# Norms by chunk, new orders at the convolution and the experts, a cache copy in eight parts, and transposes for the modulation rows

### Which function is being tuned?

```python
mod = silu(c) @ w_ada[i] + b_ada[i]          # six vectors of 1024 per sequence: sh1, sc1, g1, sh2, sc2, g2
h = rmsnorm(x, g_mix) * (1 + sc1) + sh1
y = nsa_mixer(h) if i == 0 else conv_mixer(h)
x = x + g1 * y
h = rmsnorm(x, g_ffn) * (1 + sc2) + sh2
f = (silu(h @ w_g) * (h @ w_u)) @ w_down     # layer 0; in layer 1: top 2 of 8 such experts, weighted
x = x + g2 * f
```

### What does the change do?

1. Modulation rows are turned by 4 transposes of 18 columns; DVE adds bias, high and low parts, in four folds of half a layer, after steps 6 and 18 and within `modulation`.
2. Norms 1 to 3: PE's sums of squares are put between the matmuls of the stage before. Norms 1 and 2: the first tile or two of the next stage are split earlier, `norm_split` multiplies, shifts and splits chunk by chunk. A one-column Sqrt ahead of `deviation` and a one-column Silu ahead of the experts load their tables early.
3. Convolution: its split buffers now lie where the FFN's lay, `convrows` lies below them. `w_conv_out` is streamed by halves of depth, both column halves each. DVE's order is written out; the state's transposes move to tile 2, the tail's into tile 15, the tail's copies behind norm 3.
4. Router: logits are made as 8 x 288, copied and turned; token rows are split earlier on DVE; the picking matrix comes before the clears and has its own semaphore `s_picked`.
5. The second round's If is nested in the first's; ACT and PE load the count before the experts.
6. The sliding cache is copied in eight parts, released by FFN tiles 4, 8, ... 32.

```diff
+        convrows = conv_sb("convrows", [18, 2048], F32)
+        conv_sb("conv_gap", [128, 1120], F32)
         chi = conv_sb("chi", [128, SPLIT_F, SLOT])
         clo = conv_sb("clo", [128, SPLIT_F, SLOT])
-        convrows = conv_sb("convrows", [18, 2048], F32)
...
-            for rnd in (1, 2):
-                with sp.If(c > SLOTS_E * rnd):
-                    experts(rnd)
+            with sp.If(c > SLOTS_E):
+                experts(1)
+                with sp.If(c > SLOTS_E * 2):
+                    experts(2)
...
+            for b in range(NB):
+                g.wait_ge(s_tile_done, 2 * (SPLIT_AT_F + 4 + 4 * b))
+                g.dma_start(O[7][0, b:b + 1, 0:508].rearrange("b r k g d -> b (r k g d)"),
+                            A["cache_win_kv"][0, b:b + 1, 4:512].rearrange("b r k g d -> b (r k g d)")).then_inc(s_stored, 16)
...
             def deviation(n):
+                a.activation(warm, C("eps"), ACT.Sqrt)
                 a.wait_ge(s_ss_done, n + 1)
...
-            norm(1)
-            for i in range(1, TILES_F):
+            a.wait_ge(s_group_pv, 4)
+            squares(1, range(3))
+            ffn_hi(0)
+            ffn_hi(1)
+            squares(1, range(3, DC))
+            deviation(1)
+            scale_shift(1)
+            for i in range(2, TILES_F):
                 ffn_hi(i)
+                if i == 39:
+                    squares(2, range(4))
...
-            norm(2)
+            conv_hi(0)
+            squares(2, range(4, DC))
             a.dma_start(strow, A["state_conv"][0].rearrange("b j d -> (b j) d")).then_inc(s_state_in, 16)
+            deviation(2)
+            conv_hi(1)
+            scale_shift(2)
...
+            def fold(q):
+                lay, r = q // 2, slice(24 * (q % 2), 24 * (q % 2) + 24)
+                v.wait_ge(s_mod_turned, 6 * q + 6)
+                m = modT[:, lay].rearrange("p v c s -> p (v c) s")[:, r]
+                rows = ps[:, 2, 0:432].rearrange("p (c s) -> p c s", s=18)
+                link(v.tensor_tensor(m, rows[:, :, 0:9], b_adaT[:, lay, r].unsqueeze(2).to_broadcast([128, 24, 9]), ALU.add))
+                v.tensor_tensor(m, m, rows[:, :, 9:18], ALU.add).then_inc(s_mod_half, 1)
...
+            def norm_split(n, xh, xl, half=None):
...
+                for c in range(DC + 1):
+                    if c < DC:
+                        v.tensor_tensor(nT[:, c, :], xT[:, c, :], rstd[:], ALU.mult).then_inc(s_xhat_ready, 1)
+                        v.wait_ge(s_xhat_ready, 8 * n + c + 1)
...
+                        link(v.tensor_tensor(nS, nS, modT[:, lay, k + 1, c, 1:9].unsqueeze(2).to_broadcast([128, NB, NT]), ALU.mult))
+                        ins = v.tensor_tensor(hS, nS, modT[:, lay, k, c, 1:9].unsqueeze(2).to_broadcast([128, NB, NT]), ALU.add)
+                        ins.then_inc(s_h_chunk if c < 7 else s_h_sample, 1)
+                    if c:
+                        d = c - 1
+                        v.wait_ge(s_h_prompt, 8 * n + d + 1)
...
+                        link(v.tensor_copy(xh[:, d, :], hT[:, d, :]))
+                        v.tensor_tensor(xl[:, d, :], hT[:, d, :], xh[:, d, :].bitcast(F32), ALU.subtract).then_inc(s_h_split, 1)
+                        if half and d == 3:
+                            half()
...
+            residual(0, 2, from_wo, range(3))
             ffn_lo(0)
+            ffn_lo(1)
+            residual(0, 2, from_wo, range(3, DC))
+            norm_split(1, hTh, hTl)
+            for i in range(2, TILES_F):
                 ffn_lo(i)
+                if i == 38:
+                    residual(0, 5, from_dn, range(4))
...
             conv_lo(0)
+            residual(0, 5, from_dn, range(4, DC))
+            norm_split(2, cTh, cTl, lambda: conv_lo(1))
+            conv_lo(2)
...
+            for i in range(3, 7):
+                conv_lo(i)
+            for c in range(4):
+                inner(c)
+            conv_lo(7)
+            outer(0)
+            conv_lo(8)
+            outer(1)
+            outer(2)
+            conv_lo(9)
+            outer(3)
+            for i in range(10, 13):
+                conv_lo(i)
+            for c in range(4, 8):
+                inner(c)
+            conv_lo(13)
+            outer(4)
+            outer(5)
+            conv_lo(14)
+            outer(6)
+            outer(7)
+            conv_lo(15)
...
                 for b in range(4):
-                    o = ((k % 12) * 4 + b) * 9
-                    ins = mm(ps[:, 2, o:o + 9], modrow[:, 128 * b:128 * b + 128], C("fold", 18), 0, 1)
+                    o = ((k % 6) * 4 + b) * 18
+                    ins = pe.transpose(ps[:, 2, o:o + 18], modrow[:, 128 * b:128 * b + 128], ident[0:18, 0:18])
...
+                    if nd[done] >= 3:
+                        norm(1, (nd[done] - 3,))
...
+                    if t == 40:
+                        norm(2, range(4))
...
+            for kc in range(DC):
+                pe.wait_ge(s_h_prompt, 24 + kc + 1)
+                ins = mm(ps[0:8, 7, 0:NTOK], wr[:, kc, :], hT[:, kc, :], kc, DC)
+            ins.then_inc(s_lgT_done, 1)
...
+            to_tokens(hT, (0, 1))
+            pe.wait_ge(s_lgT_taken, 1)
+            for t, (t0, m) in enumerate(TOK):
+                ins = pe.transpose(ps[0:m, 7, 288 + 8 * t:296 + 8 * t], lgT[:, t0:t0 + m], ident[0:8, 0:8])
+            ins.then_inc(s_logits_done, 1)
+            to_tokens(hT, range(2, 6))
...
-                pe.wait_ge(s_gather_ready, g + 1)
+                pe.wait_ge(s_picked, g + 1)
```

More of the change, by code:

```diff
@@ L267, in trunk @@
         peb = small[:, 44:46]
+        warm = small[:, 60:61]
+        lgT = actM[0:8, 0, 0:NTOK]
         mx4, sm4 = smp[:, 296:300], smp[:, 300:304]
@@ L457, in trunk @@
         T_CO = len(stream)
-        for ch in range(2):
-            pair(A["w_conv_out"][0], ch * 512)
+        for h in range(2):
+            for ch in range(2):
+                stream.append([(0, 128, quarter(A["w_conv_out"][0], 512 * h, ch * 512, 4, 512), 4)])
         T_MOE = len(stream)
@@ L843, in _ @@
             norm(3)
+            a.wait_ge(s_lgT_done, 1)
+            a.activation(lgT, ps[0:8, 7, 0:NTOK], ACT.Copy).then_inc(s_lgT_taken, 1)
+            for i in range(6):
+                a.wait_ge(s_rows_done, i + 1)
+                t, h = i // 2, i % 2
+                m = TOK[t][1]
+                a.activation(hNh[0:m, t, 512 * h:512 * h + 512], ps[0:m, i, :], ACT.Copy).then_inc(s_rows_hi, 1)
             a.wait_ge(s_logits_shift, 1)
             a.activation(lg[:], lg[:], ACT.Exp).then_inc(s_logits_exp, 1)
+            a.activation(warm, C("eps"), ACT.Silu)
             def gathered(g):
@@ L1315, in _ @@
             v.wait_ge(s_group_o, 4)
-            residual(0, 2, from_wo)
-            norm(1)
             def ffn_lo(i):
@@ L1366, in _, with inner @@
             v.wait_ge(s_state_taken, 1)
-            for c in range(DC):
-                for i in {0: range(2, 8), 2: (8,), 4: range(9, 14)}.get(c, ()):
-                    conv_lo(i)
+            def inner(c):
                 k = 3 * (c // 4) + 2
@@ L1581, in _, with norm @@
             pe.wait_ge(s_x_ready, 8)
-            def norm(n):
-                for c in range(DC):
+            def norm(n, cs=range(DC)):
+                for c in cs:
                     if n and c == 0:
@@ new lines, in _ @@
+            for i in range(12, TILES_C):
+                half, ch = (i - 12) // 2, i % 2
+                pe.wait_ge(s_lo_ready, 2 * (SPLIT_AT_C + i + 1))
+                if i == 13:
+                    pe.wait_ge(s_u_ready, 8)
+                for q in range(4):
+                    kc = 4 * half + q
+                    if i == 15 and q == 2:
+                        norm(3, range(4))
+                    if i == 15 and q == 3:
+                        pe.wait_ge(s_tail_ready, 1)
+                        for c in range(DC):
+                            ins = pe.transpose(ps[0:18, 1 + c // 4, 128 * (c % 4):128 * (c % 4) + 128], tail[:, c, :], ident)
+                            if c % 4 == 3:
+                                ins.then_inc(s_tail_turned, 1)
+                    pe.wait_ge(s_z_ready, kc + 1)
+                    for b in range(4):
+                        ins = split_mm(ps[:, 4 * ch + b, 0:NTOK], *w_block(chi, clo, i, q, b), zTh[:, kc, :], zTl[:, kc, :],
+                                       kc == 0, kc == 7)
+                ins.then_inc(s_tile_done, 2)
```

209 lines of the change are left out of this document (97 added, 112 removed).

### Where does the old version spend its time?

The page is one execution under the profiler, slowest core; times in us unless marked ns, Lnnn a source line. Parts: engine busy times, 40 slices in busy tenths (PEclk is TensorE's granted clock), DMA queues, the critical chain, the costliest instruction groups (busy, mean ns, idle before and its releaser), DMA issues.

```text
span 2182.8 us, 31266 instructions
## 1 busy us (share of the span) xinstructions
PE 1990.5 (91%) x10717; PEld 1579.6 (72%) x10717; DVE 1524.8 (70%) x2040; ACT 1181.0 (54%) x1338; POOL 32.6 (1%) x58
## 2 busy tenths in 40 slices
PE   5988899888689999978779999999999999999993
PEld 3655534655569999978658888888888888888882
DVE  6656620576525444355679898998989899998984
ACT  4545400244213333242267777878777787887761
POOL 0000000200200000000000000000000000000000
PEclk9999999889999999989879999999999999999996
DMA  9878713400877444434159999999999999999960
GB/s 302 286 273 304 270 62 97 130 1 20 272 211 285 162 170 167 162 117 136 60 187 345 351 337 348 356 363 341 342 353 338 349 352 362 334 352 348 340 247 24
DMA packets 259723, 537.68 MB, mean 246 GB/s; under 512 B 14877, under 2 KB 51973, under 8 KB 259367
## 3 DMA queue, kind: packets, MB, share of 16 engines
q1 hardware_dynamic: 253906, 516.14, 67.0%
q0 software_dynamic: 3520, 17.64, 2.4%
q10 hardware_dynamic: 2196, 2.61, 0.4%
HBM read 533.32 MB, written 11.35 MB: 250 GB/s over the span
## 4 chain that ended last, share of the span: by engine, by line
PE 79%; DVE 8%; issue 4%; SPq 3%; ACT 2%; DMA 1%; DVEq 0%; ACTq 0%; POOL 0%; PEldq 0%
PE ps L2149 14%; PE ps L1561 13%; PE ps L2114 9%; PE ps L2116 9%; PE ps L2115 9%; PE ps L1955 5%; PE ps L1957 5%; PE ps L1956 5%; SPq L547 2%; PE ps L2062 2%; DMA ring<-in_w_ada 1%; PE ps L2098 1%; DVE alo L928 1%; PE ps L1614 1%; PE ps L1846 1%
## 5 line engine op out<-in xcount | busy, mean ns | idle before, releaser
L1503 DVE TENSOR_TENSOR wlo<-ring,whi 128x1024 fp32r<-128x1024 f32 x672 | 797.3, 1222 | 84.3 <-ACT whi L879 59.1
L879 ACT ACTIVATE whi<-ring 128x1024 fp32r<-128x1024 f32 x672 | 707.3, 1062 | 210.6 <-PE ps L2116 130.6
L2114 PE MATMUL ps<-whi,XTh 128*128 128x512 f32 x896 | 355.3, 397 | 4.4 <-DVE wlo L1503 4.4
L2116 PE MATMUL ps<-whi,XTl 128*128 128x512 f32 x896 | 350.5, 391 | 0.0
L2115 PE MATMUL ps<-wlo,XTh 128*128 128x512 f32 x896 | 350.4, 391 | 0.0
L2114 PEld LDWEIGHTS ps<-whi,XTh 128*128 128x128 f32 x896 | 168.7, 188 | 37.6 <-issue 4.8
L2116 PEld LDWEIGHTS ps<-whi,XTl 128*128 128x128 f32 x896 | 168.7, 188 | 36.6
L1322 DVE TENSOR_TENSOR flo<-ring,fhi 128x2048 fp32r<-128x2048 f32 x42 | 96.3, 2292 | 138.0 <-ACT fhi L669 138.0
L2115 PEld LDWEIGHTS ps<-wlo,XTh 128*128 128x128 f32 x896 | 169.0, 189 | 32.1
L669 ACT ACTIVATE fhi<-ring 128x2048 fp32r<-128x2048 f32 x42 | 80.4, 1915 | 174.6 <-PE ps L1957 174.6
L928 DVE TENSOR_TENSOR alo<-ring,ahi 128x2048 fp32r<-128x2048 f32 x48 | 109.4, 2281 | 62.4 <-ACT ahi L662 62.2
(11 more groups left out here) (358 smaller groups left out, 3081.6 us busy)
## 6 DMA issues: line engine op xcount, KB each, us to landing
ring<-in_w_moe_gu SPq DMA_DIRECT2D x224, 1024.0 KB, 6.7
ring<-in_w_moe_down SPq DMA_DIRECT2D x112, 1024.0 KB, 7.2
ring<-in_w_ada SPq DMA_DIRECT2D x48, 1024.0 KB, 8.2
ring<-in_w_ff_gu SPq DMA_DIRECT2D x28, 1024.0 KB, 5.5
ring<-in_cache_cmp_kv SPq DMA_DIRECT2D x128, 128.0 KB, 2.6
ring<-in_w_ff_down SPq DMA_DIRECT2D x14, 1024.0 KB, 5.0
ring<-in_cache_sel_kv SPq DMA_DIRECT2D x96, 128.0 KB, 2.5
ring<-in_w_conv_in SPq DMA_DIRECT2D x12, 1024.0 KB, 5.0
```

The costliest lines, as they stand in the source:

```text
L879: a.activation(whi[:, i % SPLIT, c0:c0 + HALF], ring[:, (T_MOE + i) % RING, c0:c0 + HALF], ACT.Copy).then_inc(s_split_hi, 1)
L1503: v.tensor_tensor(wlo[:, i % SPLIT, c0:c0 + HALF], ring[:, (T_MOE + i) % RING, c0:c0 + HALF], whi[:, i % SPLIT, c0:c0 + HALF].bitcast(F32) ...
L2114: pe.matmul(out, XTh[:, kc, :], hi, start=kc == 0, stop=False)
L2116: ins = pe.matmul(out, XTl[:, kc, :], hi, start=False, stop=kc == 7)
```

### How long did it take before?

| | us |
|---|---|
| median of 3 runs (lowest to highest) | 2181.61 (2178.82 to 2182.03) |
| profiled execution | 2184.45 |
| its span, first to last instruction | 2182.8 |
| PE busy, PEld busy | 1990.5, 1579.6 |
| DVE busy, ACT busy | 1524.8, 1181.0 |
| mean granted clock of PE | 0.958 |
| bytes moved by DMA | 537.7 MB, mean 246 GB/s |

### What happened to the run time?

Run time went down by 2.2%.

The changed kernel takes 2132.68 us (median of 4 runs, 2130.66 to 2136.55) where the kernel before took 2180.22 (4 runs): a ratio of 0.9779, with an interval of 0.9764 to 0.9794. The forecast was 2146.5 us with a range from 2136 to 2161.

What follows compares the result with a forecast made beforehand. PE was taken as full in the FFN and experts, losing time only where stages hand over. Savings of 3.9 + 4.0 + 4.5 + 10.5 + 7.3 + 5.0 = 35.2 us gave a median of 2146.5 us, range 2136 to 2161.

Steps and rivals of the forecast that it cites:

- an unchanged 126.8 us an expert: Expert loop: a sign that the forecast is right, each expert still taking 126.8 us after the change.
- Attention output to FFN: From the output projection to the first FFN matmul: PE starts sooner, 4.0 us saved, bounds 1 to 6.
- Convolution end to experts: From the convolution's end to the first expert matmul: 48.5 becomes 41.2 us, 7.3 saved, bounds 2 to 13.
- The end: After the last share: one skipped If less (3.7 us) and a table load under the sums, 5.0 us saved.
- Modulation rows: Folds before the attention: 4 transposes a step instead of 4 two-pass matmuls, 3.9 us saved, bounds 1 to 5.
- FFN to convolution: From the FFN's end to the first convolution matmul: 16.9 us becomes 12.4, 4.5 saved, bounds 1 to 6.
- the convolution: Convolution stage: the new order cuts PE's waits, 122.0 us becomes 111.5, 10.5 saved, bounds 7 to 13.
- the cache's parts: Sliding cache copy beside the FFN: eight parts spread over tiles 4 to 32 cost nothing.
- The clock: Rival, chance 0.15: with shorter gaps PE may stay at 2.4 GHz, 8 us more saved, 2138.5 us.
- VectorE's chunk chain: Rival, chance 0.15: at both norms a chunk takes 2.4 us instead of 1.5, PE loses 13 us, 2159.5.
- The If and the Silu: Rival, chance 0.10: the nested If saves nothing (3.7 us) and the table loads stay (2.6 us), 2153 us.
- bound by transfers: Rival, chance 0.03: weight transfers at 334 GB/s hold up the experts, 41 us slower, 2187.5; decides below 335.6 GB/s.

Runs made afterwards that it cites:

- the padded one: The changed kernel with idle PE gaps filled by small matmuls of two constants into a free PSUM bank: 2128.58 us, ratio 0.9748.

### Why was the prediction wrong?

**The step that failed** is in its first paragraph: of the experts' 1014.1 us PE is busy for 1005.8, "there only fewer PE instructions help, and the diff removes none from those loops". The 8.3 us between the two numbers were never asked for. They stand in one row of the groups by line, behind one releaser, and the Silu took them away (two runs, both directions). The Silu was in the sum, as 1.28 us for "the table load at 1112.53"; that row was one of eight of its kind. The right term was 8.5 in place of nothing. With it the sum is 43.7 of the 47.5 us, and the forecast 2138.0, inside its range. The sign "an unchanged 126.8 us an expert" failed with it: it is 125.7.

**Terms that were mis-sized.** Attention output to FFN: 5.0 at the upper of each code's two clock levels (46.6 us in three kernels with the old code, 41.6 in the changed one), not 4.0; the 6.7 of the table holds 1.7 of the clock's chance. The 2.4 us from the reciprocal to PE came out as 2.6, and the deviation starts 0.7 us behind the sums, not 0.95; PE's clock, for which I took 0.4 off, cost 0.1 at most: the FFN is 2.15 us longer, and its four sums are 2.06. Convolution end to experts: 8.6, not 7.3; logits to gather took 10.0 (10.3 predicted) and gather to the first expert 11.25 (11.3), but the router ran partly at full clock, 5.5 us and not 6.5. The low parts of the token rows did not go under the exponential and the position matmuls: they stand on the chain, 3.58 us, and those two run under them. The end: 5.8 for 5.0, since of the two stalls of 7.4 us together 2.81 are left, 4.6 less where I took 3.7, and the deviation's load is away. Modulation rows: some 5.5 for 3.9, with chance as large as the difference.

**Steps that held.** FFN to convolution 4.7 for 4.5, the convolution 111.1 us for 111.5 with gaps of 0.5 and 1.2 us (against the 124.2 us of three other profiles of the old code the gain is 13.1, not 11.0), one stall instead of two at the end, and the cache's parts at nothing against the kernel before. But that last value hid two of some 6.6 us with opposite signs: the sooner FFN would have cost them with one piece, and the parts give them back.

**The rivals.** The clock did not hold in the changed kernel: the gather took 6.37 us as before. It can be made to, and then gives 6.0 us where 8 were priced. VectorE's chunk chain kept its pace of 1.5 us; PE waits for it once in the convolution, 0.4 us in the changed kernel and 1.7 in the padded one, where the clock holds. The If and the Silu both did what they say: an If carries 3.7 us, not 0.1, and the Silu more than its term. The experts are not bound by transfers: 1005.4 us, 125.7 an expert, is 350 GB/s, above the 335.6 from which it would decide.

### What carries over to other kernels?

Before a loop is called full, look up who ended its last per cent of idle time and how often each group of the loop occurs: a row "x8" in a loop of eight turns is paid eight times, whatever it costs where one first sees it. A loop that begins in one state of an engine (here the activation table) and ends in another pays for the way back in each turn; bring the engine into the end state ahead of it. And when a stage starts sooner, ask which transfer its late start used to cover.

### What did the runs show of the chip that I had not expected?

- Table loads that repeat with the loop: 16 of 1.28 us in eight turns, none after one activation ahead of the loop; PE lost 1.04 us a turn although ACT was busy for only 796.1 of 1014.1 us there.
- A copy of 8.1 MB on one queue holds up another queue's 1 MB transfers until it ends: 34.6 us to landing instead of 5.0. What TensorE loses by it is more than the gap that it stands: gaps of 3.6, 4.8 and 6.3 us, but 6.7, 6.5 and 8.0 us lost, as its clock falls with the gap.
- Matmuls of constants in the gaps held PE's granted clock at 0.95 instead of 0.73 in the stretch ahead of the experts (1 is 2.4 GHz) and saved 6.0 us in all. Where they ran on past the moment when the data was there, the work behind them began later: by 1.2 us ahead of the gather, and by 4.0 at the end, where nothing was won.
- What the same code takes differs by stage: 201.0 to 209.9 us in the attention, 122.1 or 124.2 us in the old convolution, at a clock of 0.95 or 0.93, 111.1 to 111.5 us in the changed one, where nothing in it was edited. A difference of 3 us between two whole times says nothing here, one of 3 us in a later stage does.
